# A retention unit moved to the front of a decoder layer, loads of the next stage moved ahead of the stage boundaries, and eight feed-forward rows moved into the attention stage

## The edit

The change has four parts. The retention unit (0, R, 0) is projected before (0, G, 0); its merge waits for that unit, and the scans and exponentials of head 0 are done within the first unit; the first weight loads are reordered (w_inh 1 after the norm of tile 9, 0 and 2 after tile 18, instead of 0, 1, 2 after tiles 3, 10, 18). The projections get a fourth PSUM bank in turn; scores go to the bank that the second half of the updates uses. The tiles of the attention stage are laid out so that several lie on memory that is free earlier: the first two merged tiles, the gain row, the sample tile and a residual tile are loaded before the mixer's last stores, TensorE and VectorE pass the boundary later than their own last mixer work, and the load of w_xo goes from before the boundary to after the first five tiles. The hscr load of the first feed-forward block is issued before the last attention block, and its first eight rows are computed between the last transposes of the attention stage.

```diff
     def __init__(self, make):
         self.of = {e: make("phase_" + e) for e in ("pe", "act", "dve", "pool", "sp")}
 
-    def end(self, engine, e, n):
+    def done(self, engine, e, n):
 
         engine.drain().then_inc(*self.of[e].up(n))
+
+    def others(self, engine, e, n):
+
         for o in self.of:
             if o != e:
                 engine.wait_ge(*self.of[o](n))
 
+    def end(self, engine, e, n):
+        self.done(engine, e, n)
+        self.others(engine, e, n)
+
 
 
 def _units():
     us = []
     for h in range(4):
-        us += [(h, "G", 0), (h, "R", 0), (h, "G", 4), (h, "G", 1), (h, "R", 1)]
+        us += [(h, "R", 0), (h, "G", 0)] if h == 0 else [(h, "G", 0), (h, "R", 0)]
+        us += [(h, "G", 4), (h, "G", 1), (h, "R", 1)]
         if h == 3:
             us.append((3, "MK", 0))
         us += [(h, "R", 4), (h, "G", 2), (h, "R", 2)]
...
             return sb(shape, dt, ph)
         t2.KV = [ms([128, 2, D], BF16) for _ in range(4)]
         t2.KTs = [ms([128, 8, 256], BF16) for _ in range(2)]
-        t2.KV += [ms([128, 2, D], BF16) for _ in range(NKV - 4)]
+        t2.m = [ms([128, D], BF16) for _ in range(2)]
+        t2.mT = [ms([128, 8, 128], BF16) for _ in range(2)]
+        t2.gpost = {"g_post_mix": ms([128, D], F32)}
+        t2.xs = ms([128, D], F32)
+        t2.x = [ms([128, D], F32) for _ in range(8)]
+        t2.hT = ms([128, 8, 512], BF16)
+        t2.qT = ms([128, 8, 512], BF16)
+        t2.pT = ms([128, 8, 512], BF16)
         t2.KT = ms([128, 8, 256], BF16)
         t2.Vp = ms([128, 2, D], BF16)
-        t2.x = [ms([128, D], F32) for _ in range(8)]
-        t2.m = [ms([128, D], BF16) for _ in range(2)]
-        t2.mT = [ms([128, 8, 128], BF16) for _ in range(2)]
+        t2.p = [ms([128, 4, 256], BF16) for _ in range(2)]
+        t2.KV += [ms([128, 2, D], BF16) for _ in range(NKV - 4)]
         t2.tmp = [ms([128, D], F32) for _ in range(2)]
         t2.xn = [ms([128, D], BF16) for _ in range(5)]
-        t2.hT = ms([128, 8, 512], BF16)
-        t2.qT = ms([128, 8, 512], BF16)
-        t2.p = [ms([128, 4, 256], BF16) for _ in range(2)]
-        t2.pT = ms([128, 8, 512], BF16)
         t2.hf = [ms([128, 8, 128], BF16) for _ in range(2)]
-        t2.gpost = {n: ms([128, D], F32) for n in ("g_post_mix", "g_post_xa")}
+        t2.gpost["g_post_xa"] = ms([128, D], F32)
         t2.mx = ms([128, 12], F32)
         t2.sm = ms([128, 12], F32)
         t2.rc = ms([128, 12], F32)
         t2.Zq = [ms([128, 8, 128], BF16) for _ in range(NZ)]
...
         def ms(shape, dt):
             return sb(shape, dt, ph)
         UP0 = ms([128, 3, 8, 512], BF16)
-        t3.DN = ms([128, 7, 4, D], BF16)
+        t3.hT = ms([128, 4, 8, 128], BF16)
+        t3.DN = [ms([128, 4, D], BF16) for _ in range(5)]
         t3.uT = ms([128, 32, 512], BF16)
-        t3.hT = ms([128, 4, 8, 128], BF16)
+        t3.sq = [ms([128, 512], BF16) for _ in range(2)]
+        t3.DN += [ms([128, 4, D], BF16) for _ in range(2)]
         t3.x = [ms([128, D], F32) for _ in range(3)]
         t3.tmp = [ms([128, D], F32) for _ in range(2)]
         t3.g = ms([128, D], F32)
-        t3.sq = [ms([128, 512], BF16) for _ in range(2)]
         t3.junk = ms([128, D], BF16)
...
     def pl(c):
-        return PLACE[c] % 3
+        return PLACE[c] % 4
...
     def pe_chunk(pe, c):
         n = PLACE[c]
-        b = n % 3
-        if n >= 3:
-            pe.wait_ge(*drained(CHUNKS[n - 3]))
+        b = n % 4
+        if n >= 4:
...
             for i in range(4):
                 mm = pe.transpose(out=bank16(4)[:, i * 128:(i + 1) * 128], in_=m.ke[:, i * 128:(i + 1) * 128], identity=identb[:])
             mm.then_inc(*p_T.up(u))
-            if last is not None:
-                pe.wait_ge(*d_AT(last))
+            free(5)
             for i in range(4):
-                mm = pe.matmul(out=bank(3)[:, i * 128:(i + 1) * 128], lhsT=m.ke[:, i * 128:(i + 1) * 128], rhs=m.qe[:, i * 128:(i + 1) * 128], start=True, stop=True)
+                mm = pe.matmul(out=bank(5)[:, i * 128:(i + 1) * 128], lhsT=m.ke[:, i * 128:(i + 1) * 128], rhs=m.qe[:, i * 128:(i + 1) * 128], start=True, stop=True)
             mm.then_inc(*p_S.up(u))
 
...
         def scores_R():
-            if last is not None:
-                pe.wait_ge(*d_AT(last))
+            free(5)
             pe.wait_ge(*a_qkT(u))
             for i in range(4):
-                mm = pe.matmul(out=bank(3)[:, i * 128:(i + 1) * 128], lhsT=m.qkT[:, i, 128:256], rhs=m.qkT[:, i, 0:128], start=True, stop=True)
+                mm = pe.matmul(out=bank(5)[:, i * 128:(i + 1) * 128], lhsT=m.qkT[:, i, 128:256], rhs=m.qkT[:, i, 0:128], start=True, stop=True)
             mm.then_inc(*p_S.up(u))
 
         def update(hf):
             if a == "G":
                 pe.wait_ge(*d_T(u))
             if hf:
-                free(5)
+                pe.wait_ge(*d_AT(u))
...
         for j in range(5):
             expz(act, 0, j)
         softplus(act, 0)
-        decays(act, 0)
-        expcum(act, (0, "G", 0))
...
         if u is not None:
-            if u[1:] == ("R", 0):
+            if u[1:] == ("R", 0) and u[0]:
                 expcum(act, (u[0], "G", 4))
             if u[1] == "R" and u[2] in (1, 2):
                 expcum(act, (u[0], "G", u[2] + 1))
         while mine:
             mine.pop(0)()
         if u is not None:
+            if u == FIRST:
+                decays(act, 0)
+                expcum(act, (0, "G", 0))
+            if u == (0, "G", 0):
...
             if n and (n - 1) % 2 == 0:
                 hT_copy(dve, n - 1)
         hT_copy(dve, 18)
-        scans(dve, 0)
         for n, u in enumerate(UNITS):
             w = UNITS[n - 1] if n and is_core(UNITS[n - 1]) else None
             dve_period(dve, u, w)
...
             pre = [turn, mask]
             mid = [lambda: state(0), lambda: state(1), lambda: None, lambda: (after(0) if w[1] == "R" else None),
                    lambda: None if w[1] == "R" else after(0), lambda: after(1)]
-            if w[1] == "R":
-                mid += [lambda: merge(0), lambda: merge(1)]
+            if w[1] == "R" and w != FIRST:
+                mid += [lambda: merge(w, 0), lambda: merge(w, 1)]
+            if w == (0, "G", 0):
+                mid += [lambda: merge(FIRST, 0), lambda: merge(FIRST, 1)]
...
-            mid += [lambda: stats(0), lambda: merge(0)] if w[1] == "R" else [lambda: gla_out(0)]
+            mid += [lambda: stats(0), lambda: merge(w, 0)] if w[1] == "R" else [lambda: gla_out(0)]
...
                 scans(dve, h + 1, range(3 * n, min(3 * n + 3, 17)))
+            if u == FIRST:
+                scans(dve, 0, range(3 * n, min(3 * n + 3, 17)))
...
     def pool_mixer(pool):
         pool.dma_start(out=identb[:], in_=cd["ident"].ap()).then_inc(*ld_cb.dma("all"))
         for n in range(19):
             pool.wait_ge(*a_sq("mix", n))
             rstd(pool, ss[:, n:n + 1], rs[:, n:n + 1], 1.0 / D, EPS, g_rs.up("mix", n), ("mix", n))
-            if n in (3, 10, 18):
-                load_w(pool, (3, 10, 18).index(n))
-        midcum(pool, 0)
+            if n == 9:
+                load_w(pool, 1)
+            if n == 18:
+                load_w(pool, 0)
+                load_w(pool, 2)
...
         pool.wait_ge(*p_c(*_chunks_of(UNITS[-1])[-1]))
-        load_w(pool, 12)
+        for hf in range(2):
+            pool.wait_ge(*st_kv[hf]("MK", 1))
+        load_kv(pool, 0)
         pool_period(pool, None, UNITS[-1])
...
+        if u == FIRST:
+            midcum(pool, 0)
...
             h, a, b = w
+            if u is None:
+
+                sp.wait_ge(*p_c(*_chunks_of(w)[-1]))
+                sp.wait_ge(*p_c("z", 3, 4))
+                sp.wait_ge(*a_eb((3, "G", 3), 1))
+                for hf in range(2):
+                    sp.wait_ge(*st_kv[hf]("MV", 1))
+                sp.wait_ge(*st_m[2]((3, "R", 4)))
+                sp.wait_ge(*st_m[0]((3, "R", 0)))
+                load_m(sp, MORD[0])
+                load_m(sp, MORD[1])
+                sp.dma_start(out=t2.gpost["g_post_mix"][:], in_=row(gvec["g_post_mix"], 0, D)).then_inc(*ld_t.dma("mix"))
+                sp.dma_start(out=t2.xs[:], in_=xin(16)).then_inc(*ld_xs.dma("all"))
+                load_r(sp, (0, 0))
             if b == 4:
...
                                      in_=m.mg16[:, 2 * hf:2 * hf + 2, :]).then_inc(*st_m[hf].dma(w))
+        load_m(sp, MORD[2])
         for a in "GR":
...
         pe.wait_ge(*ld_w[2](10))
+        last = UNITS[-1]
+        for hf in range(2):
+            pe.wait_ge(*out_read(last, hf))
         merged_t(MORD[0])
         merged_t(MORD[1])
+        for c in CHUNKS[-4:]:
+            pe.wait_ge(*drained(c))
+        pe.wait_ge(*d_AT(last))
         mo(MORD[0])
         merged_t(MORD[2])
         mo(MORD[1])
+        phase.others(pe, "pe", 1)
         merged_t(MORD[3])
         mo(MORD[2])
         kt(-1)
...
-        for t in xo_order(3):
-            norm_t("f", t)
+        fs = xo_order(3)
+        norm_t("f", fs[0])
```

(221 more changed lines are left out.)

21 lines of the change are left out of this document (3 added, 18 removed).

## The program it belongs to

```python
def mixer_block(h, pos, s_gla, s_ret, ...):
    z = h @ w_in
    (gq, gk, gv, gr, ga_low, rq, rk, rv, rg, gate_a, gate_b) = split(z)
    log_alpha = log_sigmoid(ga_low @ w_gla_a2 + b_gla_a) / 16
    o_g, s_gla_new = chunked_decay_linear_attn(heads(gq) * 128 ** -0.5, heads(gk), heads(gv), heads(log_alpha), s_gla)
    o_g = rmsnorm(o_g, g_gla_head) * silu(gr)
    # retention: decay 1 - 2^(-5-h) of the head alone, positions by rotation
    o_r, s_ret_new = chunked_decay_linear_attn(rotary(heads(rq), pos), rotary(heads(rk), pos) * 128 ** -0.5, heads(rv), log_dec, s_ret)
    o_r = groupnorm(o_r, g_ret_head) * silu(rg)
    return (sigmoid(gate_a) * o_g + sigmoid(gate_b) * o_r) @ w_mix_out, s_gla_new, s_ret_new

# inside chunked_decay_linear_attn, for each chunk
    b = cumsum(ac, axis=2)
    qe = qc * exp(b); ke = kc * exp(-b)
    scores = where(causal, qe @ ke.T, 0)
    o = scores @ vc + qe @ S
    S = exp(b_last) * S + (kc * exp(b_last - b)).T @ vc

def layer(x, ...):
    m, s_gla_new, s_ret_new = mixer_block(rmsnorm(x, g_pre_mix), ...)
    x = x + rmsnorm(m, g_post_mix)
    x = x + rmsnorm(cross_attn(rmsnorm(x, g_pre_xa), mem_k, mem_v, w_xq, w_xo), g_post_xa)
    hf = rmsnorm(x, g_pre_ffn)
    return x + rmsnorm(square(relu(hf @ w_up)) @ w_down, g_post_ffn)
```

## The kernel as it stood

| what | value |
|---|---|
| median of 3 runs | 1840.34 us |
| profiled execution: own time | 1839.98 us |
| its slowest core: span | 1838.4 us |
| TensorE busy | 1477.7 us (80%) |
| VectorE, ScalarE, GpSimd busy | 812.1, 622.2, 480.2 us |
| shares of the chain that ended last | PE 58%, DVE 11%, issue 9%, DMA 9%, ACT 6%, POOL 4% |
| projections of the mixer, L454 | 459.1 us busy; idle before them 14.4 us, most of it waiting for DVE L933 |
| feed-forward up (L2039) and down (L2051) | 237.8 and 235.8 us busy; idle before them 20.4 (for t<-hscr) and 1.8 us (for t<-w_dn) |

### One profiled run, no edit

One profiled execution on the slowest core, in us unless ns is written; L12 is line 12 of the kernel. 1 busy time (PEld: TensorE's weight loads), 2 busy tenths in 40 slices (PEclk: granted clock), 3 DMA queues, 4 the chain that ended last, 5 costly groups with the idle time before them and its releaser, 6 DMA issues.

```text
span 1838.4 us, 28820 instructions; the slowest of 8 cores (1823.5 to 1838.4 us)
## 1 busy us (share of the span) xinstructions
PE 1477.7 (80%) x8940; PEld 806.8 (44%) x8940; DVE 812.1 (44%) x1605; ACT 622.2 (34%) x1220; POOL 480.2 (26%) x685
## 2 busy tenths in 40 slices
PE   2488897889778977997586777777459999999997
PEld 1245454445444544554243434433224444545453
DVE  2346566655666567656144444533123041313140
ACT  2434343434333343433235354433312031213030
POOL 1122233222423243323334334350410201110102
PEclk8679899999999999998788889887779999999999
DMA  8742226122602252348740816395699201111100
GB/s 186 186 92 74 68 66 107 41 75 83 109 25 87 94 80 44 118 103 139 199 97 22 167 59 106 113 142 111 108 210 157 69 23 53 57 41 47 63 24 35
DMA packets 105771, 169.13 MB, mean 92 GB/s; under 512 B 7636, under 2 KB 59860, under 8 KB 105624
## 3 DMA queue, kind: packets, MB, share of 16 engines
q0 software_dynamic: 36496, 61.94, 22.1%
q1 hardware_dynamic: 69128, 105.36, 17.9%
HBM read 182.54 MB, written 46.66 MB: 125 GB/s over the span
## 4 chain that ended last, share of the span: by engine, by line
PE 58%; DVE 11%; issue 9%; DMA 9%; ACT 6%; POOL 4%; POOLq 1%; DVEq 1%; SPq 1%; ACTq 0%; another core or an unknown queue 0%
PE ps L454 15%; PE ps L2039 13%; PE ps L2051 13%; PE ps L1404 4%; DMA t<-xp 2%; PE ps L459 2%; DMA xscr<-t 2%; PE ps L1434 2%; ACT t L719 2%; DVE t L993 1%; DVE t L881 1%; PE ps L1389 1%; DMA t<-mscr 1%; PE ps L585 1%; DVE t L921 1%
## 5 line engine op out<-in xcount | busy, mean ns | idle before, releaser
L454 PE MATMUL ps<-t 128*128 128x256 bf16 (+1 forms) x2720 | 459.1, 322 | 14.4 <-DVE t L933 6.4
L454 PEld LDWEIGHTS ps<-t 128*128 128x128 bf16 x2720 | 263.6, 100 | 174.8 <-issue 52.0
L2039 PE MATMUL ps<-t 128*128 128x384 bf16 (+1 forms) x1280 | 237.8, 349 | 20.4 <-DMA t<-hscr 20.4
L2051 PE MATMUL ps<-t 128*128 128x512 bf16 x1088 | 235.8, 379 | 1.8 <-DMA t<-w_dn 1.8
L1121 POOL TENSOR_SCALAR t<-t 128x1 f32<-128x1 f32 (+1 forms) x140 | 29.2, 209 | 690.0 <-ACT t L2072 398.4
L2039 PEld LDWEIGHTS ps<-t 128*128 128x128 bf16 x1280 | 125.6, 98 | 132.1 <-issue 22.9
L2051 PEld LDWEIGHTS ps<-t 128*128 128x128 bf16 x1088 | 106.5, 98 | 130.0 <-issue 2.2
L2085 DVE SCALAR_TENSOR_TENSOR t<-ps,t 128x384 bf16<-128x384 f32 (+1 forms) x160 | 97.4, 610 | 146.6 <-ACT t L2067 146.6
L1175 POOL TENSOR_TENSOR t<-t 128x512 f32<-128x512 f32 x64 | 82.3, 1287 | 305.4 <-DVE t L935 305.2
L786 ACT ACTIVATE t<-ps 128x512 f32<-128x512 f32 x136 | 80.5, 592 | 205.7 <-PE ps L454 202.5
L2067 ACT ACTIVATE t<-ps 128x384 bf16<-128x384 f32 (+1 forms) x160 | 85.3, 533 | 177.4 <-PE ps L2039 150.4
(11 more groups left out here) (161 smaller groups left out, 1908.2 us busy)
## 6 DMA issues: line engine op xcount, KB each, us to landing
t<-xp SPq DMA_DIRECT2D x32, 512.0 KB, 6.4
t<-w_inh POOLq DMA_DIRECT2D x8, 2048.0 KB, 18.5
xscr<-t SPq DMA_DIRECT2D x17, 512.0 KB, 5.6
t<-xscr SPq DMA_DIRECT2D x17, 512.0 KB, 3.8
t<-sgla SPq DMA_DIRECT2D x16, 512.0 KB, 8.0
oglas<-t SPq DMA_DIRECT2D x16, 512.0 KB, 3.0
t<-sret SPq DMA_DIRECT2D x16, 512.0 KB, 8.1
orets<-t SPq DMA_DIRECT2D x16, 512.0 KB, 3.0
```

The lines of the kernel that those rows point to most:

```text
L454: mm = pe.matmul(out=bank(b)[:, off:off + w], lhsT=m.hT[:, k, c0 + i * 128:c0 + (i + 1) * 128], rhs=sl[:, k, w0:w0 + w], start=(k == 0), s ...
L2039: mm = pe.matmul(out=bank(r % 4)[:, 0:nt].rearrange("p (i t) -> p i t", i=T), lhsT=w[:, k, (f % 4) * 128:(f % 4) * 128 + 128], rhs=t3.hT[: ...
L2051: mm = pe.matmul(out=PSD[2 + n % 2][:, hf * 512:(hf + 1) * 512], lhsT=t3.uT[:, f, i * 128:(i + 1) * 128], rhs=w_dn_piece(f // 4)[:, f % 4, ...
```

## Timing with the edit

Run time stayed within half a per cent, down by 0.47%.

The changed kernel takes 1831.96 us (median), the kernel before 1839.7 us. The ratio to the kernel before is 0.9953 with a 95% interval of 0.9939 to 0.9968, so 8.6 us less (0.47% of 1839.7), where 33 us less had been forecast. The profiled execution took 1828.09 us, its slowest core (core 7) 1826.5 us.

The account below looks back on a forecast made before the run. The prediction took TensorE to bound the steady parts and the change to work at three seams where it starves. Terms of 15 + 6 + 6 + 4 = 31 us gave 1809, stated as 1807 us, range 1785 to 1828.

Parts of the forecast that it names:

- the bank: Mixer: a fourth projection bank meets the 14.4 us that projections wait for drained banks; 6 us gained.
- the decays: Start: the first projection no longer needs decay tables; 11.6 us leave the front, half comes back inside the first unit.
- the early feed-forward rows: Attention to feed-forward: eight rows earlier and no hscr load give 9 + 14 us; late down weights leave 4 us.
- A weight load leaves the normalization stage: Start: one 2.1 MB load fewer during normalization, 13.8 us by the software queue's rate; 9 us of it expected.
- strongest way to the other side: Mixer: scores wait for the previous unit's last state update in their shared bank; 60 us, about 1869 us; over 2% slower 0.02.
- Early loads for attention: Mixer to attention: first norms about 24 us earlier, but the query projection waits for w_xo until about 929; 6 us remain.

## Afterwards

### Why the prediction was wrong: half of the expected gain met a new wait

The main cause of the 8.6 us gained (ratio 0.9953) is one weight load fewer in the normalization stage: the kernel before, with nothing but its first weight loads reordered, reached 0.995. The other parts of the change sum to about nothing: the early loads gain some 7 us on the way into attention, and the fourth projection bank gives 4 to 8 us back. The forecast was 33 us (31 as the sum of the five terms below), with 1785 us to 1828 us as its range; the kernel took 1832 us. Three of the terms failed: the bank, put at 6 us gained, cost 4 to 8; the decays, put at 6, and the early feed-forward rows, put at 4, gained nothing.

1. *A weight load leaves the normalization stage, 9 us.* Right. On the mean of the cores the first decay projection starts at 85.8 us instead of 94.8 with the loads reordered alone. The input tiles, which another engine's queue loads, landed in 6.9 us instead of 8.7 (median, as a mean over the cores), and ScalarE, first to read them, waited 26.7 us for them instead of 33.7 (mean of the cores). The Trainium skill says in "DMA: Bandwidth & Descriptors", section "Issuing engines are not separate DMA queues", that DMAs started by sync and by gpsimd run on the same 16 engines and interleave. These traces agree: with one gpsimd load fewer in the stage, the tiles loaded by sync landed 1.8 us sooner.

2. *Taking the decays out of the first projection's way, 6 us.* Wrong: nothing. The prediction read the start at 114.27 us in the chain of waits as the first projection, 11.6 us after the decays' first step. It was the first after a wait. The chain lists what ended last, not what an engine did meanwhile. TensorE's timeline, core 1, before and then after (start us, us, what, idle time before it):

```profile
101.62 5.76 PE L459 MATMUL ps<-t 128*128 128x512 bf16 x16
107.21 1.89 PE L454 MATMUL ps<-t 128*128 128x512 bf16 x8
114.27 13.19 PE L454 MATMUL ps<-t 128*128 128x256 bf16 x72 [5.17 <-DVE t L901]
```

```profile
90.58 16.62 PE L484 MATMUL ps<-t 128*128 128x256 bf16 x96
107.03 1.89 PE L489 MATMUL ps<-t 128*128 128x512 bf16 x8
108.76 0.61 PE L539 MATMUL ps<-t 128*128 128x128 bf16 x8
109.20 1.89 PE L489 MATMUL ps<-t 128*128 128x512 bf16 x8
116.27 0.58 PE L546 MATMUL ps<-t 128*128 128x128 bf16 x4 [5.18 <-ACT t L778]
```

Before, three banks of projections already ran under the scans and exponentials, and only 5.17 us were lost to them. After, TensorE waits 5.18 us for the first unit's transposed queries, which ScalarE copies behind the same exponentials. That second wait the prediction had seen, but it weighed it against 11.6 us, of which only 5.2 were idle, and took half of it back where all of it came back. With the gated unit first again in the changed kernel the ratio to the kernel before was 0.9931 (0.9909 to 0.9952), no worse than 0.9953.

3. *A fourth bank for projections, 6 us.* Wrong in sign. The prediction set it against 14.4 us of idle time before the projections, but 5.2 us of these were the wait for the decays of step 2, counted a second time. The 14.0 us of waits for banks that VectorE drains, other than that one, went (core 1), and 13.8 us of waits of the second state updates for the mask came, because the bank was taken from the scores, which had to share one with those updates. With three banks put back the changed kernel reached 0.9911 of the time before, some 8 us better (4 us by the mixer's length); the sum of TensorE's waits in the mixer fell from 111.6 to 105.1 us. The prediction had named the shared bank as its strongest way to the other side, but looked for the wait at the scores, and at 60 us. A saved wait of one instruction is not a saved wait of its engine: here the sum of all TensorE's waits in the mixer was 112.4 us before and 111.6 after.

4. *Early loads for attention, 24 us, of which w_xo takes 18 back; 6 us remain.* Right in mechanism and size. From the last projection of the mixer to the first query projection it is 68.6 us instead of 75.3. TensorE waits there 18.4 us (core 1) for w_xo, though the query projection does not read it. With that wait moved to the projection that does, the stretch fell to 52.3 us and the kernel to 0.9861 of the time before, 17 us below the changed one. So the early loads are worth 23 us, and the wait took 16 of them back.

5. *Eight feed-forward rows early, 4 us.* Right in mechanism, off in size: nothing. The rows and the early tiles save TensorE's time at the boundary (9.8 us idle ahead of the up projections instead of 20.4), but the down weights are issued behind it as before. TensorE comes sooner and waits 17.9 us (core 1) for them where it had waited 1.8. With the rows put back behind the boundary the ratio was 0.9964 (0.995 to 0.9979), not told apart from 0.9953 (0.9939 to 0.9968). With half the down weights left unloaded, which computes another result, the wait vanished and the ratio was 0.9828. From the first query projection to the end it is 891.7 us with the rows and 891.4 before.

By these runs the terms are 9, 0, minus 4 to minus 8, 7 and 0 us, in sum 8 to 12, beside a measured 8.6. What stays open is the exact cost of the fourth bank (two measures differ by 3 us), why TensorE's wait for the transposed queries is longer with it (41.5 us against 35.4 with three banks, core 1), and whether the new order costs something beside it.

### What to carry to other kernels

Read the engine's own timeline at the place where a chain of waits resumes: the gap to be won is the idle time printed there, not the distance between two links of the chain. When work is moved ahead of a boundary, look up what the engine needs next and when that is issued; here four of five gains met a wait for a load, a mask or a copy, and three of them went into it whole. A wait placed ahead of a stage, for data that only its end reads, can cost most of the gain of that stage, here 16 of 23 us.

### What was not expected of the hardware

Leaving out half of the down weights gained 23 us where the wait for them was 17.9 us (core 1). The rest went with the clock, as far as core 1 and core 7 show: from 1340 to 1440 us core 1 ran 364 matmuls with the waits and 456 without. The 92 fewer are 20.2 us at 219 ns each, 2.3 us more than the wait; on core 7 (361 and 465) it is 6.3 us more than its 16.1 us of waiting. After the third of the four waits four matmuls took 1.86 us (465 ns each), at a granted clock of 0.50, against 102 in 23.66 us (232 ns each) after the last. From 1340 to 1440 us core 1's granted clock was 0.90, against 0.98 without the waits. TensorE in the changed kernel, core 1:

```profile
1391.74 1.86 PE L2177 MATMUL ps<-t 128*128 128x512 bf16 x4 [3.12 <-DMA t<-w_dn]
1396.69 23.66 PE L2177 MATMUL ps<-t 128*128 128x512 bf16 x102 [3.08 <-DMA t<-w_dn]
```

The matmuls of 465 ns, at a granted clock of 0.50, are TensorE at the lower of its two levels (1.2 and 2.4 GHz).
